# Attention scores of a two-block model from high and low float32r parts, and one value projection moved ahead of the scores in the last layer

## The edit

Scores from parts.

The scores become three passes, each over both row halves: high by high, high query by low key, low query by high key. ScalarE makes the high part of the keys once, and of the queries pair of heads by pair of heads, the first two pairs before the exponentials and the others two pairs ahead of their use, in two buffers; VectorE makes the low parts in the same order. The buffers lie under arrays that are not in use then. In the last layer, the first value quarter is computed before the first scores instead of after them.

```diff
+        ak_high, aq_high = under([P, TT]), under([P, 2, SEQ], TT)
...
+        aq_low = att_low
...
+        ak_low = under([P, TT], MO_AT)
...
                 def att_scores(n):
                     h, c0, nk = jobs[n]
-                    pe.wait_ge(*when(("akrope", l)))
-                    pe.wait_ge(*when(("aqrope", l, h // 4)))
-                    pe.wait_ge(*when(("aqnorm", l, h // 2)))
                     for b in range(2):
                         for e in range(2):
                             unit(("atts", l, n + e, b), SCORE_BANKS)
+                    halves = [slice(0, 64), slice(64, 128)]
                     for b in range(2):
+                        us = [ps[:, units[("atts", l, n + e, b)], 0:nk] for e in range(2)]
+                        queries = slice(c0 + b * P, c0 + (b + 1) * P)
+                        highs = aq_high[:, n // 2 % 2, b * P:(b + 1) * P]
+                        pe.wait_ge(*when(("aq_high", l, n // 2)))
                         for e in range(2):
-                            part = slice(e * 64, (e + 1) * 64)
-                            u = ps[:, units[("atts", l, n + e, b)], 0:nk]
-                            mm(u, aq[part, h // 2, c0 + b * P:c0 + (b + 1) * P], ak[part, 0:nk]).then_inc(*pe.step(("full", ("atts", l, n + e, b))))
+                            mm(us[e], highs[halves[e], :], ak_high[halves[e], 0:nk], True, False)
+                        pe.wait_ge(*when(("ak_low", l)))
+                        for e in range(2):
+                            mm(us[e], highs[halves[e], :], ak_low[halves[e], 0:nk], False, False)
+                        pe.wait_ge(*when(("aq_low", l, n // 2)))
+                        for e in range(2):
+                            mm(us[e], aq_low[halves[e], h // 2, queries], ak_high[halves[e], 0:nk], False, True).then_inc(*pe.step(("full", ("atts", l, n + e, b))))
...
+                ahead = quarters(0, len(jobs))[:1] if lo else []
+                for quarter in ahead:
+                    project_values(quarter, VALUE_BANKS)
                 att_scores(0)
                 for n in range(len(jobs)):
-                    todo = quarters(n, len(jobs))
+                    todo = quarters(n, len(jobs))[0 if n else len(ahead):]
...
                 a.wait_ge(*when(("mcol", l)))
+
+                def query_high(pair):
+
+                    h, c0, nk = jobs[2 * pair]
+                    scalar.activation(aq_high[:, pair % 2, :], aq[:, h // 2, c0:c0 + SEQ], ACT.Copy).then_inc(*a.step(("aq_high", l, pair)))
+
+                a.wait_ge(*when(("akrope", l)))
+                scalar.activation(ak_high[:, :], ak, ACT.Copy).then_inc(*a.step(("ak_high", l)))
+                a.wait_ge(*when(("aqrope", l, 0)))
+                query_high(0)
+                query_high(1)
                 a.wait_ge(*when(("aqrope", l, 1)))
-                a.wait_ge(*when(("akrope", l)))
...
                     if n + 1 < len(jobs):
                         exps(n + 1)
+                    if n % 2 == 0 and n + 4 < len(jobs):
+                        query_high(n // 2 + 2)
...
+                def query_low(pair):
+
+                    h, c0, nk = jobs[2 * pair]
+                    x = aq[:, h // 2, c0:c0 + SEQ]
+                    v.wait_ge(*when(("aq_high", l, pair)))
+                    vector.tensor_tensor(aq_low[:, h // 2, c0:c0 + SEQ], x, aq_high[:, pair % 2, :].bitcast(F32), ALU.subtract).then_inc(*v.step(("aq_low", l, pair)))
+
+                v.wait_ge(*when(("ak_high", l)))
+                vector.tensor_tensor(ak_low[:, :], ak, ak_high[:, :].bitcast(F32), ALU.subtract).then_inc(*v.step(("ak_low", l)))
+                query_low(0)
+                query_low(1)
                 att_max(0)
                 for n in range(len(jobs)):
                     if n + 1 < len(jobs):
                         att_max(n + 1)
                     att_prob(n)
+                    if n % 2 == 0 and n + 4 < len(jobs):
+                        query_low(n // 2 + 2)
```

More of the change, by code:

```diff
@@ L437, in program @@
         c_row = sb("c_rows", [P, 3, D])
+        laid.append(1)
+        ak_high, aq_high = under([P, TT]), under([P, 2, SEQ], TT)
         ada_dot = sb("ada_dot", [P, D])
```

## The program it belongs to

```python
ATTN_HEADS = 8
ATTN_KV_HEADS = 2
ATTN_HEAD_DIM = 64

def attend(q, k, v):
    """q (B, Q, KV, G, d); k, v (B, K, KV, d) -> (B, Q, KV, G, d), one softmax over all K keys."""
    s = jnp.einsum("bqhgd,bkhd->bhgqk", q, k).astype(jnp.float32) * ATTN_HEAD_DIM ** -0.5
    p = jax.nn.softmax(s, axis=-1).astype(v.dtype)
    return jnp.einsum("bhgqk,bkhd->bqhgd", p, v)

def token_mixers(...):
    ...
    k_c = attn_heads(ak_c, ATTN_KV_HEADS, k_norm_w)
    k_x = apply_rope(attn_heads(ak_x, ATTN_KV_HEADS, k_norm_w), cos, sin)
    q_x = apply_rope(attn_heads(aq_x, ATTN_HEADS, q_norm_w), cos, sin).reshape(...)
    attn_x = latent_attention(q_x, jnp.concatenate([k_c, k_x], axis=1), jnp.concatenate([v_c, v_x], axis=1)) @ w_attn_out
    ...
    if not want_ctx:          # the last layer
        return out_x, None
    ...
    attn_c = attend(q_c, k_c, v_c).reshape(b, n_ctx, ATTN_DIM) @ w_attn_out
```

## The kernel as it stood

| | |
|---|---|
| time, median of 3 runs | 2171.51 us (2169.66 to 2172.67) |
| profiled execution, its own time | 2161.5 us |
| span of the profiled execution | 2159.6 us |
| TensorE (PE) busy | 2110.3 us, 98% |
| TensorE weight loads (PEld) busy | 1854.0 us, 86% |
| VectorE (DVE) busy | 1634.2 us, 76% |
| ScalarE (ACT) busy | 1034.4 us, 48% |
| GpSimd (POOL) busy | 110.6 us, 5% |
| chain that ended last | PE 85%, DVE 12%, ACT 2%, DMA 1% |
| granted TensorE clock | 0.999 of full speed |

### One profiled run, no edit

The page is one execution under the profiler, slowest core; times in us unless marked ns, Lnnn a source line. Parts: engine busy times, 40 slices in busy tenths (PEclk is TensorE's granted clock), DMA queues, the critical chain, the costliest instruction groups (busy, mean ns, idle before and its releaser), DMA issues.

```text
span 2159.6 us, 34129 instructions
## 1 busy us (share of the span) xinstructions
PE 2110.3 (98%) x14170; PEld 1854.0 (86%) x14170; DVE 1634.2 (76%) x2956; ACT 1034.4 (48%) x1684; POOL 110.6 (5%) x86
## 2 busy tenths in 40 slices
PE   5999999999999999999999999999999999999999
PEld 4999889988878877788888888888988889998999
DVE  5988989888588775557874899985468867777994
ACT  3457635675343453453222555451344546544773
POOL 0000000000000321210000000000000323000000
PEclk9999999999999999999999999999999999999999
DMA  9874577445131111135552455545442222664553
GB/s 344 275 246 152 188 242 236 157 141 192 60 98 59 59 59 40 40 107 156 197 183 79 153 192 192 193 143 185 152 119 79 79 79 69 186 215 157 196 185 128
DMA packets 280810, 324.54 MB, mean 150 GB/s; under 512 B 28496, under 2 KB 261456, under 8 KB 280528
## 3 DMA queue, kind: packets, MB, share of 16 engines
q1 hardware_dynamic: 280656, 322.36, 45.3%
HBM read 321.29 MB, written 1.05 MB: 149 GB/s over the span
## 4 chain that ended last, share of the span: by engine, by line
PE 85%; DVE 12%; ACT 2%; DMA 1%; issue 0%; SPq 0%; ACTq 0%; DVEq 0%
PE ps L791 83%; DVE ring L2176 1%; DVE parts L2223 1%; DVE arena L2664 1%; DVE parts L2632 1%; DVE parts L2446 1%; DVE arena L2323 1%; PE ps L1332 1%; DMA ring<-w_in 1%; ACT hT L1792 0%; DMA ring<-w_ada_t 0%; ACT w_high L1593 0%; DVE ada_dot L2176 0%; DVE arena L2792 0%; DVE arena L2681 0%
## 5 line engine op out<-in xcount | busy, mean ns | idle before, releaser
L791 PE MATMUL ps<-parts,w_high 128*128 128x256 f32 (+1 forms) x6808 | 1161.0, 320 | 3.2 <-DVE parts L2959 0.9
L791 PEld LDWEIGHTS ps<-parts,w_high 128*128 128x128 f32 x6808 | 987.2, 188 | 116.1 <-issue 11.6
L791 PE MATMUL ps<-parts,parts 128*128 128x256 f32 (+2 forms) x3596 | 621.5, 314 | 7.4 <-DVE parts L2446 4.2
L791 PEld LDWEIGHTS ps<-parts,parts 128*128 128x128 f32 (+1 forms) x3596 | 518.9, 188 | 57.4 <-DVE parts L2446 5.7
L1593 ACT ACTIVATE w_high<-ring 128x1024 fp32r<-128x1024 f32 (+3 forms) x454 | 451.4, 1010 | 228.0 <-PE ps L791 144.7
L2632 DVE TENSOR_TENSOR parts<-ring,w_high 128x1024 fp32r<-128x1024 f32 (+2 forms) x294 | 336.8, 1151 | 118.4 <-ACT w_high L1593 118.2
L2176 DVE CUSTOM_DVE_ANT_0 ring<-ring,c_rows,cols 128x1024 f32<-128x1024 f32 x144 | 182.8, 1278 | 27.6 <-DMA ring<-ada_w_t 12.9
L2122 POOL TENSOR_TENSOR parts<-ring,w_high 128x512 fp32r<-128x512 f32 x80 | 110.3, 1404 | 1728.5 <-ACT w_high L1593 1728.5
L791 PE MATMUL ps<-arena 128*64 128x256 f32 (+7 forms) x928 | 173.4, 393 | 1.7 <-DVE arena L2771 1.1
L2664 DVE SCALAR_TENSOR_TENSOR arena<-arena,cols 128x512 f32<-128x512 f32 (+1 forms) x240 | 158.5, 660 | 6.2
L791 PEld LDWEIGHTS ps<-arena 128*128 128x128 f32 (+2 forms) x928 | 117.6, 169 | 44.5 <-issue 19.4
(11 more groups left out here) (270 smaller groups left out, 1697.0 us busy)
## 6 DMA issues: line engine op xcount, KB each, us to landing
ring<-w_in SPq DMA_DIRECT2D x118, 1024.0 KB, 5.1
ring<-ada_w_t SPq DMA_DIRECT2D x48, 1024.0 KB, 4.9
ring<-ffn_w_up SPq DMA_DIRECT2D x44, 1024.0 KB, 5.2
ring<-w_ada_t SPq DMA_DIRECT2D x24, 1024.0 KB, 7.1
ring<-w_out SPq DMA_DIRECT2D x16, 1024.0 KB, 5.2
ring<-ffn_w_down SPq DMA_DIRECT2D x16, 1024.0 KB, 5.4
ring<-w_out SPq DMA_DIRECT2D x16, 512.0 KB, 4.5
ring<-w_mlstm_out SPq DMA_DIRECT2D x8, 1024.0 KB, 5.3
```

Of the source, the lines that this page charges most:

```text
L791: return tensor.matmul(o, a, b, start=first, stop=last)
```

## Timing with the edit

The edit hardly moved the run time (+0.31%).

The changed kernel takes 2174.22 us (median of 20 runs, 2168.49 to 2179.51) against 2169.20 us before (20 runs, 2163.79 to 2173.67): ratio 1.0031, 95% interval 1.0023 to 1.0039. It is slower by some 5 to 7 us.

What follows compares the result with a forecast made beforehand. TensorE, busy 98% of the span, was taken to set the end. Terms: -4.0 (passes) + 3.0 (first layer) + 0.9 (last layer) + 0.5 (VectorE waits) = +0.4 us, giving 2172.0 us, range 2167 to 2177.

Steps and rivals of the forecast that it cites:

- the likeliest case: Whole kernel: time stays within 0.2% of the kernel before, chance 0.69.
- The delay of the first scores in the first layer: Layer 0, start of attention: first scores await parts, so the first call ends about 3.0 us later than 725.81.
- The chain: Layer 0: ScalarE's weight part until 726.36, key part 0.60, query part 0.38, then VectorE's remainders, ending near 728.1.
- The two subtractions of VectorE: Layer 0, before the first scores: key remainder takes 0.7 us and query remainder 0.4 us.
- The gain of the passes: Score calls on TensorE: four short fall to about 0.9 us, eight long to 1.5; 0.6 + 3.4 = 4.0 us gained.
- the strongest rival: Score calls: halves of new passes don't overlap, about 14 us with the waits, 2185 us; slower by over 0.2% has 0.17.
- The loss at the start of the last layer: Last layer: ScalarE copies values later, so TensorE resumes near 1701.8 instead of 1700.90; 0.9 us lost.
- slide 1.2 us together: Last layer: the chain of maximum, table load and exponentials moves 1.2 us later, with ScalarE's copy of the values after it.
- The longer waits on VectorE: Later pairs in attention: VectorE gets 0.4 us more each, lengthening waits of 0.57 and 0.70 that already show; 0.5 us.

## Review

### Why the prediction kept its range and missed its likeliest case

The forecast was 2172.0 us, 0.4 us over the 2171.51 us then known for the kernel before, with 0.69 on a change within 0.2% and 0.17 on slower. The time, 2174.22 us, lies in the forecast range of 2167 to 2177, but the kernel is slower by 0.31% (0.23% to 0.39%): the sum of the terms was about 5 us short, and the likeliest case was the wrong one. That the time came within 2.2 us of the forecast is in part luck: the 2171.51 us lay 2.3 us above the 2169.20 that the kernel before took in the runs compared here.

**The main cause of the slowdown** is the start of attention in the first layer. The first scores must wait for parts that ScalarE and VectorE can make only then. TensorE stands still for 3.92 us in three waits, its granted clock falls to 0.50 (the 1.2 GHz level) for some 6.5 us, 4 of them full work, and the first transposes come 6.74 us later than before; the quicker passes win 1.24 us of it back by the end of the stage. With one quarter of the value projection put ahead of the scores in that layer too, and everything else of the change kept, the standstill was 1.20 us, the clock stayed at 1.00, and the kernel took 2168.72 us, 1.0003 of the kernel before (0.9990 to 1.0016).

Point by point:

- **The delay of the first scores in the first layer was forecast at 3.0 us; this is the step that failed.** The chain, ScalarE's queue and then two subtractions of VectorE, was right, and the first wait came as read. But the first call ended 5.0 us later (9.09 instead of 4.05 us behind the start of the last eight products `parts,w_high` ahead of attention), and the transposes behind it 6.74. The wait was priced as time only, while the products behind it run at the lower clock: the first call's own products took 2.12 us (3.54 us from their start to the next product, less 1.42 us of waits inside) instead of 0.90, and the two value quarters took 7.49 us instead of 5.79, some 2.9 us together. The subtractions were priced too short as well (next point): the last part needed was ready 7.9 us behind the start of those eight products, where the forecast had 6.3. So, as an estimate, about 1.5 of the 3.7 us by which this term was short are the subtractions, and the rest the clock. The kernel before, with nothing but a wait of 4.31 us put at this place, showed the clock alone: 0.50, the first transposes 5.94 us later, 1.6 us more than the wait itself, and 1.0024 of its time. The Trainium skill ("TensorE: Matmul & The Clock Gate", What's actually happening) gives the engine two clock states, 1.2 and 2.4 GHz, set by how busy it has been; the rows at 0.50 and 1.00 agree.
- **The two subtractions of VectorE that the first scores wait for were priced at 0.7 and 0.4 us and took 1.34 and 1.48.** GpSimd was subtracting at the same time. With its subtraction held back until they were done the first took 0.69 us, two of the second kind 0.76 us together, and the kernel took 2171.20 us, 1.0015 of the kernel before (0.0016 less than the changed kernel). The Trainium skill ("SBUF — State Buffer", Who interferes with whom) says that a VectorE instruction with two SBUF inputs contends with a GpSimd instruction that reads SBUF; these runs agree. The trace of before had the warning: an addition of 512 columns by VectorE took 1.66 us at 715.24, beside two subtractions of GpSimd (2.99 us from 713.37), and 0.69 us at 718.33 without one.
- **The gain of the passes was forecast at 4.0 us.** It is 0.17 us for a short call (1.07 to 0.90) and 0.33 for a long one (1.92 to 1.59). The two row halves do overlap: twelve products of a short call take 0.90 us, where twelve at the rate of a value quarter (24 in 2.81 us) would take 1.4. So the strongest rival, that they would not, did not come about. But the gain of the two first calls was counted although their later end was counted too; for the other ten calls it is 3 x 0.17 + 7 x 0.33 = 2.8 us.
- **The loss at the start of the last layer was forecast at 0.9 us and was 1.22 us, close in part by luck.** As forecast, TensorE stood behind ScalarE's copy of the values, 2.46 us instead of 0.69. But the maximum, the table load and the exponentials were to slide 1.2 us together, and did not. Counted from the start of the last eight products ahead of attention, the first maximum started 3.1 us later (7.58 instead of 4.45 us): besides the quarter ahead, VectorE's two query remainders took 2.93 us beside GpSimd's subtraction, TensorE waited 0.52 us for the first of them, and VectorE took the maximum only after the second. The table load (1.28 us), which had followed that maximum, now ran ahead of it (at 4.66 us, before at 5.24), so that the exponentials started only 1.8 us later and the copy 1.2. GpSimd's subtraction makes the difference: with it held back this start was 0.29 us earlier than in the kernel before. Without the quarter ahead the start came 2.5 us later than in the changed kernel, with a clock of 0.64 behind it, so by the traces that part of the change does pay; the time, 2177.11 us, points the same way within its noise.
- **The longer waits on VectorE were forecast at 0.5 us.** The two that showed went from 0.57 and 0.70 to 0.74 and 1.08 us, 0.55 more.

With the sizes measured, the terms give -2.8 + 6.7 + 1.2 + 0.55 = +5.7 us, between the 5.0 us by which the medians differ and the 6.7 us of the ratio.

### What to carry to other kernels

A wait on an engine that was always busy can cost more than its length, as those of 2.50 and 4.31 us did here: price the work behind it at the lower clock too, and look for work that needs nothing new to put in front of it, as the value quarter did. Before putting a two-input subtraction of VectorE on the critical path, look at what GpSimd does in those microseconds; starting its work 1.4 to 2.0 us later was worth some 3 us here. And where a first call ends later, its own gain is already in that number.

### What was not expected of the hardware

The clock fell after waits of 2.50, 0.60 and 0.82 us close together in the first layer, and after 2.29 and 0.91 us when the last layer had no quarter ahead, but stayed at 1.00 through the last layer of the changed kernel, where waits of 0.52 and 2.46 us have 4.1 us of work between them (1702.05 to 1706.18). Closeness alone does not explain it: with GpSimd's subtraction held back the wait of 2.50 us in the first layer stood alone, and the clock still fell. The waits that it fell after stand behind sixteen products of 4x4 elements (from 723.90 to 725.05 in the changed kernel), the one of 2.46 us behind full-size products; no run separates this from their lengths, so the cause stays open.

The profiled spans differ by 11.1 us, more than the two attention stages explain. In the last stage 24 products came every 2.72 us in the profiled execution of the kernel before (2020.05 to 2022.77) and every 2.83 us in that of the changed one (2022.51 to 2025.34), at a granted clock of 1.00 in both. The kernel with a quarter ahead in both layers showed 2.82 us (2022.51 to 2025.33) as well and yet has the median of before, and the kernel before with one wait added, which has nothing of the change, showed 2.83 us (2019.22 to 2022.05). So the rhythm is not the change's and does not decide the result; the execution of the kernel before that was profiled, at 2161.5 us, was a quick one, below all of the 20 runs. What sets that rhythm stays open.
